# Attention probabilities turned by VectorE and 16 on-chip transfers instead of by TensorE, with the value product moved into the next value chunk

**Profile.** One profiled execution on the slowest core, in us unless ns is written; L12 is line 12 of the kernel. 1 busy time (PEld: TensorE's weight loads), 2 busy tenths in 40 slices (PEclk: granted clock), 3 DMA queues, 4 the chain that ended last, 5 costly groups with the idle time before them and its releaser, 6 DMA issues.

```text
span 219.0 us, 3968 instructions
## 1 busy us (share of the span) xinstructions
PE 212.4 (97%) x1596; PEld 202.0 (92%) x1596; DVE 166.4 (76%) x226; ACT 141.5 (65%) x222; POOL 14.2 (6%) x38
## 2 busy tenths in 40 slices
PE   7999999999999999999999999999999999999990
PEld 3899999999999999999999999998999999998870
DVE  1887996979978999899787899779436869647433
ACT  4893997999895985916388925944018660195353
POOL 4586000000000000000000000000000000000000
PEclk9999999999999999999999999999999999999998
DMA  5999867750555189502479546490810450000005
GB/s 173 373 406 423 368 244 302 289 192 3 192 192 195 24 334 399 203 3 60 107 270 385 238 166 244 181 352 21 322 64 0 187 199 0 3 0 0 3 0 192
DMA packets 9505, 40.01 MB, mean 183 GB/s; under 512 B 1296, under 2 KB 2960, under 8 KB 5776
## 3 DMA queue, kind: packets, MB, share of 16 engines
q1 hardware_dynamic: 9200, 39.46, 48.5%
q10 hardware_dynamic: 288, 0.31, 0.4%
HBM read 37.66 MB, written 1.05 MB: 177 GB/s over the span
## 4 chain that ended last, share of the span: by engine, by line
PE 97%; DVE 0%; issue 0%; ACT 0%; POOL 0%; DVEq 0%; POOLq 0%
PE work L302 71%; PE acc L302 25%; PE work L461 1%; DVE xt L1068 0%; POOL zeros L256 0%; ACT rms L794 0%; ACT gs L790 0%; DVE rinv L1066 0%; DVEq L1065 0%; POOLq L1125 0%
## 5 line engine op out<-in xcount | busy, mean ns | idle before, releaser
L302 PE MATMUL work<-hhi,whi 128*128 128x256 f32 x304 | 87.4, 287 | 0.0
L302 PE MATMUL work<-hhi,wlo 128*128 128x256 f32 x304 | 84.7, 279 | 0.0
L302 PE MATMUL work<-hlo,whi 128*128 128x256 f32 x304 | 84.7, 279 | 0.0
L812 DVE TENSOR_TENSOR wlo<-raw,whi 128x2048 fp32r<-128x2048 f32 (+2 forms) x35 | 70.8, 2043 | 6.9 <-ACT whi L551 6.1
L551 ACT ACTIVATE whi<-raw 128x2048 fp32r<-128x2048 f32 (+2 forms) x35 | 59.2, 1713 | 0.9 <-DMA raw<-w 0.7
L302 PEld LDWEIGHTS work<-hhi,whi 128*128 128x128 f32 x304 | 57.1, 188 | 0.6 <-issue 0.2
L302 PEld LDWEIGHTS work<-hhi,wlo 128*128 128x128 f32 x304 | 57.6, 189 | 0.0
L302 PEld LDWEIGHTS work<-hlo,whi 128*128 128x128 f32 x304 | 57.2, 188 | 0.3
L714 ACT ACTIVATE ix<-work,rtok 128x256 f32<-128x256 f32 x8 | 3.4, 472 | 30.3 <-PE work L302 30.3
L302 PE MATMUL acc<-yhi,whi 128*128 128x256 f32 x64 | 18.0, 281 | 0.0
L302 PE MATMUL acc<-ylo,whi 128*128 128x256 f32 x64 | 18.0, 281 | 0.0
(11 more groups left out here) (116 smaller groups left out, 323.8 us busy)
## 6 DMA issues: line engine op xcount, KB each, us to landing
raw<-w SPq DMA_DIRECT2D x29, 1024.0 KB, 5.8
rr<-w_r SPq DMA_DIRECT2D x4, 512.0 KB, 5.6
raw<-first SPq DMA_DIRECT2D x7, 256.0 KB, 5.4
raw<-w SPq DMA_DIRECT2D x2, 512.0 KB, 6.7
xt<-sq SPq DMA_DIRECT2D x16, 64.0 KB, 2.0
xt<-first SPq DMA_DIRECT2D x3, 256.0 KB, 3.9
out_t<-xt SPq DMA_DIRECT2D x3, 256.0 KB, 2.3
sq<-g_last SPq DMA_DIRECT2D x1, 512.0 KB, 9.1
```

The source lines that it names most:

```text
L302: return pe.matmul(o, w_, x_, start=start, stop=stop, skip_group_check=True)
L812: tt(wlo[s][:, piece(n, c)], raw[n % NRAW][:, piece(n, c)], f(whi[s])[:, piece(n, c)], ALU.subtract)\
```

**Timings so far.**

| what | value |
|---|---|
| median of 3 executions | 221.16 us (221.03 to 221.2) |
| profiled execution | 220.99 us, span 219.0 us |
| TensorE busy | 212.4 us, 97% of the span |
| VectorE busy | 166.4 us, 76% |
| ScalarE busy | 141.5 us, 65% |
| chain that ended last | TensorE 97% of the span |
| mean granted clock | 0.997 |

**Reference program.**

```python
proj = h @ w_in
q, k, v, gate = jnp.split(proj, 4, axis=-1)
q, k = apply_partial_rotary(heads(q), cos, sin), apply_partial_rotary(heads(k), cos, sin)
logits = jnp.where(key_pos <= qpos, einsum("bhqd,bhkd->bhqk", q, k) * scale, -inf)
p = jax.nn.softmax(logits, axis=-1)
o = einsum("bhqk,bhkd->bhqd", p, v)
x = x + (o * jax.nn.silu(gate)) @ w_out
```

**Modification.** For rounds 0 to 2, VectorE turns each 32 by 32 square of the probabilities in place of its row and column (`turn_p`), after it has made the low part of K(r+1), and 16 transfers from SBUF to SBUF, issued by SyncE after a load, move the squares to their partitions (`move_p`). TensorE runs pv(r) at step 2 of the 8 steps of V(r+1), and its operand and output are read and written in pieces of 32 columns. VectorE's `y_at` and `y_low` of these rounds come after the rotation of K(r+1) (in round 0 after the split of P0 too), and ScalarE's `y_high` comes after its splits and ahead of `values(r+1)`. Round 3 is turned by TensorE as before.

```diff
+            def move_p(r):
+                sp.wait_ge(p_turned, r + 1)
+                if r:
+                    sp.wait_ge(o_done, r)
+                w_ = NB * SQ
+                for i in range(4):
+                    for j in range(4):
+                        sp.dma_start(pT[j * SQ:(j + 1) * SQ, i * w_:(i + 1) * w_],
+                                     prt[i * SQ:(i + 1) * SQ, j * w_:(j + 1) * w_]).then_inc(p_moved, 16)
             for n in range(N["P0"], len(CHUNKS)):
                 load(n)
+                for r, name in enumerate(("P0", "K3", "P2")):
+                    if n == N[name]:
+                        move_p(r)
...
             def pv(r):
-                pe.wait_ge(pT_rdy, 2 * r + 2)
+                if r < NR - 1:
+                    pe.wait_ge(p_moved, 16 * 16 * (r + 1))
...
             def value(r):
-                if r:
-                    pe.wait_ge(pT_rdy, 2 * r)
-                project_tok(f"V{r}", W[3])
+                project_tok(f"V{r}", W[3], between={2: lambda: pv(r - 1)} if r else {})
...
             def attend(r):
                 pe.wait_ge(exp_rdy, 4 * r + 4)
-                project(f"Q{r + 1}", W[0], between={3: lambda: transpose_p(r), 6: lambda: pv(r)})
+                project(f"Q{r + 1}", W[0])
...
@@ ScalarE, the round @@
-                act.wait_ge(pT_done, 2 * r + 1)
-                if r:
+                if r == NR - 1:
+                    act.wait_ge(pT_done, 1)
                     act.wait_ge(o_done, r)
-                nc.scalar.activation(pT[:, 0:3 * P], W[1][:, 0:3 * P], ACT.Copy).then_inc(pT_rdy, 1)
-                act.wait_ge(pT_done, 2 * r + 2)
-                nc.scalar.activation(pT[:, 3 * P:6 * P], W[3][:, 0:3 * P], ACT.Copy).then_inc(pT_rdy, 1)
+                    nc.scalar.activation(pT[:, 0:3 * P], W[1][:, 0:3 * P], ACT.Copy).then_inc(pT_rdy, 1)
+                    act.wait_ge(pT_done, 2)
+                    nc.scalar.activation(pT[:, 3 * P:6 * P], W[3][:, 0:3 * P], ACT.Copy).then_inc(pT_rdy, 1)
...
-                y_high(NR + r)
+                    y_high(NR + r)
                 if r < NR - 1:
                     split_hi(f"S{r + 1}")
...
                         split_hi("P0")
+                    y_high(NR + r)
                     values(r + 1)
...
+            def turn_p(r):
+                dve.wait_ge(pr_rdy, 4 * r + 4)
+                if r:
+                    dve.wait_ge(p_moved, 16 * 16 * r)
+                nc.vector.transpose(prt.rearrange("p (j n q) -> p j n q", j=4, n=NB),
+                                    pr[:, 0:NB * P].rearrange("p (n j b) -> p j n b", n=NB, j=4)).then_inc(p_turned, 1)
...
@@ VectorE, the round @@
                 if r < NR - 1:
                     split_lo(f"K{r + 1}")
+                    turn_p(r)
...
-                y_at(r)
-                y_low(NR + r)
-                if r < NR - 1:
+                    y_at(r)
+                    y_low(NR + r)
+                else:
                     rotate(f"Q{r + 1}", 2 * r + 2, W[0], qT, qT_rdy)
...
                     if r == 0:
                         split_lo("P0")
+                    y_at(r)
+                    y_low(NR + r)
```

More of the change, by code:

```diff
@@ L24 @@
 SQ = 32
+NB = 6
 EPS = 1e-6
@@ L119, in build @@
         g_bc = sq
+        prt = rr[:, 0:NB * P]
         mx, nb, rs, rc = (sb(n, HT * TT) for n in ("mx", "nb", "rs", "rc"))
@@ L172, in build @@
         turned, moved, acc_rdy = sems("turned moved acc_rdy")
+        p_turned, p_moved = sems("p_turned p_moved")
         def first_piece(k):
@@ L343, in project, with project_tok @@
                 last.then_inc(used[slot(n)], 1)
-            def project_tok(name, bank):
+            def project_tok(name, bank, between={}):
                 n = N[name]
@@ L350, in project_tok @@
                 for k in range(KT):
+                    if k in between:
+                        between[k]()
                     for t in range(TT):
@@ L454, in transpose_p @@
             def transpose_p(r):
-                if r:
-                    pe.wait_ge(y_rdy, NR // 2 + r)
+                pe.wait_ge(y_rdy, NR // 2 + r)
                 for h, b in ((0, 1), (1, 3)):
@@ L464, in pv @@
             def pv(r):
-                pe.wait_ge(pT_rdy, 2 * r + 2)
+                if r < NR - 1:
+                    pe.wait_ge(p_moved, 16 * 16 * (r + 1))
+                    if r:
+                        pe.wait_ge(y_rdy, NR // 2 + r)
+                    blocks = pT[:, 0:NB * P].rearrange("p (i n b) -> p n i b", i=4, n=NB)
+                else:
+                    pe.wait_ge(pT_rdy, 2)
+                    blocks = pT[:, 0:NB * P].rearrange("p (n i b) -> p n i b", i=4, n=NB)
                 for h in range(HT):
-                    mm(W[1][:, h * T:(h + 1) * T], vv[:, h * P:(h + 1) * P], pT[:, h * 3 * P:h * 3 * P + T], start=True)
-                    last = mm(W[1][:, h * T + P:(h + 1) * T], vv[:, CW + h * P:CW + (h + 1) * P],
-                              pT[:, h * 3 * P + T:(h + 1) * 3 * P], stop=True)
+                    o = W[1][:, h * T:(h + 1) * T].rearrange("p (n i b) -> p n i b", n=2, i=4)
+                    mm(o, vv[:, h * P:(h + 1) * P], blocks[:, 3 * h:3 * h + 2], start=True)
+                    last = mm(o[:, 1], vv[:, CW + h * P:CW + (h + 1) * P], blocks[:, 3 * h + 2], stop=True)
                 last.then_inc(o_done, 1)
@@ L720, in exponentials @@
                 if r:
-                    act.wait_ge(pT_done, 2 * r)
+                    act.wait_ge(p_turned, r)
                 for t in range(TT):
```

**Predicted.** The prediction took TensorE to bound the kernel: 3.3 us of new waits for transfers less 1.8 us of removed transposes gave +1.5 us, 222.6 us, range 220.0 to 224.2.

**Effect.** The kernel now needs 1.4% more time.

The changed kernel takes 224.33 us (median of 4 executions, 224.17 to 224.53) against 221.09 us (220.82 to 221.2) measured beside it: ratio 1.0142, 95% interval 1.0122 to 1.0163. It is 3.2 us slower. The chance of slower was 0.65; the predicted 222.6 us was 1.7 us too low, and 224.33 lies just above the range.

A forecast was written before the change was run, and what follows sets the result against it.

The forecast's parts named there:

- TensorE bounds the kernel, and only a wait that it meets can slow it: Whole kernel: the chain of waits is 97% TensorE, so only its own work or a new wait moves the end.
- The transposes are worth 1.8 us: Rounds 0 to 2: six transposes removed from TensorE in each, some 0.6 us a set, 1.8 us for three sets.
- A transfer costs SyncE 0.65 us however small it is, and the last lands at 127.9: Round 0: sixteen transfers issued 0.65 us each on SyncE, landing 2.0 us after issue, the last at about 127.9.
- The way to a faster kernel that the prediction named: Transfers of 24 KB take SyncE 0.4 us or less, y chain never met: 219.4 us; chance of faster 0.21.
- Waits of 1.5 us in round 0 and 1.5 to 2 us in round 2: At pv, TensorE waits for the last transfer: some 1.5 us in round 0, 1.5 to 2 in round 2, none in round 1.
- The sum, 3.3 us of waits less 1.8: Whole kernel: 3.3 us of TensorE waits less 1.8 us of removed transposes, +1.5 us, giving 222.6 us.
- round 2 waits 1.5 to 2 us: Round 2, at pv: same order as round 0, so TensorE waits 1.5 to 2 us for the transfers.
- A second wait stands behind the first in round 0 and doesn't add to it: Round 0: values(1) behind y_high, at about 134.7 us, would hold TensorE about 1 us even with quick transfers, without adding.

**Why the prediction was wrong.**

The main cause of the loss: SyncE issues the sixteen transfers of a round one at a time, 0.63 us each, so the last of them lands 11 to 12 us after VectorE has turned the probabilities; TensorE reaches the value product earlier, idles 1.3 us in round 0 and 2.0 us in round 2, and after the second idle stretch its clock falls to half for 3.4 us in the profiled execution. Round 2 is what the time shows: from its scores to the next ones TensorE took 28.29 us instead of 25.23. With round 2's product alone moved four steps later the kernel took 221.0 us, 3.4 us less than the changed one by the ratios. With half of the transfers issued by GpSimd and the product where it was, it took 220.76 us, and round 2 had no wait.

Point by point:

- **TensorE bounds the kernel, and only a wait that it meets can slow it.** Right. TensorE was 97% of the chain before; after, the issuing queue entered with 9%.
- **The transposes are worth 1.8 us.** About right as work, less as gain. By the starts of V1 a set of six costs 0.66 us. Round 1, which waits for nothing, gained only 0.32 us. Part of the rest went to matmuls started at a slower beat, 117.8 ns apart behind scores(1) where they had been 113.5.
- **A transfer costs SyncE 0.65 us however small it is, and the last lands at 127.9.** Right, 0.63 us and 127.3. This carried the direction, and with half of the issues on GpSimd round 2's wait was gone. In round 0 it isn't the whole limit: with two issuing engines the last issue came 4.5 us earlier and the product began only 0.7 us earlier, behind 1 MB loads that started sooner. The way to a faster kernel that the prediction named, 0.4 us for a smaller transfer, didn't open.
- **Waits of 1.5 us in round 0 and 1.5 to 2 us in round 2.** 1.3 and 2.0 us: right.
- **The sum, 3.3 us of waits less 1.8.** This is the step that failed. The term "round 2 waits 1.5 to 2 us" was sized as idle time alone, but what it cost was the idle time and the half clock behind it, 2.0 and 1.5 to 1.8 us in the profiled execution. With the wait filled by matmuls of zeros the granted clock stayed at 1.00 and the kernel took 223.17 us, 0.63% (1.4 us) less than the changed one by the ratios. That is most of the 1.7 us by which the prediction was low, and the smaller gain of round 1, 0.3 us where 0.6 was counted, is of the size of the rest. One thing doesn't fit: an execution of the changed kernel with a mean granted clock of 0.997, too high for 3.4 us at half clock (which take 0.008 off the mean), took 224.25 us like the others. So that filling the idle stretch gives back 1.4 us is measured, and that the clock is what costs it in every execution is not shown.
- **A second wait stands behind the first in round 0 and doesn't add to it.** It is that of scores(1) for the values, which ScalarE makes behind y_high, and y_high comes behind VectorE's split of P0 and y_at. Right. With the products four steps later, scores(1) waited 1.34 us for the values, the product itself was on time, and the stretch of round 0 had the same 26.04 us. With y_at moved ahead in the changed kernel it was 26.01 us, in one execution.

**What to carry to other kernels.**

Price a set of small transfers by the engine that issues them: count times issue time, plus one landing, and compare that with when the consumer comes, moved forward by the work that the change takes away from it. Then ask what the issuing engine does with the time once its queue is shorter, since the loads behind it start sooner too. An idle stretch on TensorE may cost more than its length, so look at the granted clock and at the spacing of the matmuls behind every new wait. When two chains end near one point, removing one shows nothing until the other is gone too: transfers from two engines left round 0's length at 26.04 us, early y_at left it at 26.01 us, and only both together brought it to 25.54 us.

**What the runs showed of the hardware.**

- A wait of 1.3 us in round 0 left the granted clock at 1.00; one of 2.0 us in round 2 was followed by half clock for 3.4 us, in both traces that have it. Filled with matmuls of zeros it was not. Why the shorter wait was harmless, whether by its length or by what stood around it, wasn't tried.
- Matmuls of 256 columns start at one of two beats with the granted clock at 1.00, 113.3 or 117.7 ns apart, for tens of matmuls on end; where the beat changed, another chunk began or other work had come between. The timeline of TensorE after, in Q2 of round 1, shows the slow one, 1.18 us for ten starts:

```profile
138.31 0.28 PE L321 MATMUL work<-hlo,whi 128*128 128x256 f32 x1
138.43 0.28 PE L321 MATMUL work<-hhi,wlo 128*128 128x256 f32 x1
...
139.38 0.28 PE L321 MATMUL work<-hlo,whi 128*128 128x256 f32 x1
139.49 0.28 PE L321 MATMUL work<-hhi,wlo 128*128 128x256 f32 x1
```

  In the kernel with the products four steps later the slow beat held over nearly all such matmuls from the first product to scores(3), some 50 us of them. By 4 ns a matmul (48 to a chunk, 0.2 us) that is an estimated 1.5 to 2 us, more than the 0.9 us by which that kernel, at 220.95 us, lay above the 220.0 us expected of it; but it was the profiled execution, at 222.18 us one of its slowest, and other stretches of the kernel before have the slow beat too. What picks the beat is open.
- GpSimd issued one of these transfers every 0.5 us, SyncE every 0.63 us. With both issuing in round 0, landing took 5.5 us instead of 2.9, while the DMA engines were busy with 1 MB loads (a share of 0.99 in 121 to 127 us, 0.25 in the changed kernel). That the loads are the cause is read from this, not tested. In round 2 landing took 4.2 us and TensorE didn't wait for it.
